# Probabilities times values of the token mixing: two 64-column matmuls per key block in place of one of 128 columns

### What is the reference?

```python
# A: 8 heads, window 128            B: 8 heads, block-sparse         C: 16 heads, dilated mixture
o = jnp.einsum('bkgnqs,bknsd->bkgnqd', p.astype(v.dtype), vb)                      # A
return (jnp.einsum('bhqrs,bhqrsd->bhqd', p_sel, v_sel)                             # B
        + jnp.einsum('bhqs,bhsd->bhqd', p[..., n_sel * MOBA_BLOCK:], v_own))
o = jnp.einsum('bhrnqs,bhrnsd->bhrnqd', (p / l).astype(v.dtype), vs)               # C, per pattern
...
y = jnp.concatenate([rmsnorm(oa, gain_a), rmsnorm(ob, gain_b), rmsnorm(oc, gain_c)], axis=-1)
return y @ w_out
```

### Which lines change?

For each key block, `mix` issued one matmul with all 128 value columns of the pair (both heads) stationary and all 128 columns of `pT` (both heads' tokens) moving. It gave 128 x 128 results, of which `outputs` reads two quarters: head 0's rows with head 0's tokens, head 1's rows with head 1's tokens. Now it issues two matmuls per block, one per head: 64 stationary columns, 64 moving columns, written to the 64 rows and 64 columns that `outputs` reads. Head 0 goes to PSUM rows 0 to 63, head 1 to rows 64 to 127, and the two alternate.

```diff
@@ -1023,11 +1023,13 @@
                     pe.wait_ge(k_raw_done, k_count(min(n, FIRST_C1 - 1)))
                 else:
                     pe.wait_ge(k_raw_done, 1)
-                _, bank, cols = o_at(n, 0)
-                at = ps[:, bank, cols.start:cols.start + P]
                 v, blocks = values(n), mixer_keys(n) // P
                 for b in range(blocks):
-                    last = mm(at, v[:, b, :], pT[:, feature_tile(b)], start=b == 0, stop=b == blocks - 1)
+                    for head in range(2):
+                        rows, bank, cols = o_at(n, head)
+                        first = b * P + head * OWN
+                        last = mm(ps[rows, bank, cols], v[:, b, rows], pT[:, first:first + OWN], start=b == 0,
+                                  stop=b == blocks - 1)
                 last.then_inc(mixed, 1)
```

### What did one profiled run look like?

One profiled execution on the slowest core, in us unless ns is written; L12 is line 12 of the kernel. 1 busy time (PEld: TensorE's weight loads), 2 busy tenths in 40 slices (PEclk: granted clock), 3 DMA queues, 4 the chain that ended last, 5 costly groups with the idle time before them and its releaser, 6 DMA issues.

```text
span 785.7 us, 9369 instructions; the slowest of 8 cores (779.5 to 785.7 us)
## 1 busy us (share of the span) xinstructions
PE 668.1 (85%) x4044; PEld 452.1 (58%) x4044; DVE 214.5 (27%) x387; ACT 172.9 (22%) x281; POOL 9.2 (1%) x22
## 2 busy tenths in 40 slices
PE   6999999999999999899899999766666666666775
PEld 4887787888887888677765766232323232323331
DVE  5844433435343324667522000000000000000000
ACT  6732423224322214444411100000000000000011
POOL 0000000000000000000000000000000000000000
PEclk9999999999999999999999999999999999999999
DMA  8996875636989568989989999999999999999994
GB/s 262 333 326 225 267 219 176 183 118 212 285 268 275 190 187 259 321 280 317 329 260 339 338 339 348 335 341 342 341 331 341 345 339 348 337 342 344 342 338 153
DMA packets 35915, 227.29 MB, mean 289 GB/s; under 512 B 4385, under 2 KB 4641, under 8 KB 9889
## 3 DMA queue, kind: packets, MB, share of 16 engines
q1 hardware_dynamic: 34706, 223.28, 86.1%
q0 software_dynamic: 1024, 3.15, 1.4%
q10 hardware_dynamic: 144, 0.26, 0.1%
HBM read 226.15 MB, written 0.52 MB: 288 GB/s over the span
## 4 chain that ended last, share of the span: by engine, by line
PE 46%; DMA 39%; DVE 4%; ACT 2%; issue 1%; SPq 0%; ACTq 0%
DMA raw<-stream 39%; PE ps L980 9%; PE ps L1104 9%; PE ps L982 9%; PE ps L981 9%; PE ps L1119 6%; PE ps L1030 1%; DVE slot L694 1%; ACT slot L465 1%; PE ps L1008 1%; DVE raw L700 1%; ACT slot L553 0%; DVE raw L845 0%; PE ps L1145 0%; PE ps L1299 0%
## 5 line engine op out<-in xcount | busy, mean ns | idle before, releaser
L1104 PE MATMUL ps<-raw,own 128*64 128x256 f32 x1728 | 207.5, 386 | 64.5 <-DMA raw<-stream 62.0
L1104 PEld LDWEIGHTS ps<-raw,own 128*64 128x64 f32 x1728 | 124.2, 137 | 145.1 <-DMA raw<-stream 77.0
L980 PE MATMUL ps<-slot 128*128 128x512 f32 (+2 forms) x432 | 162.9, 377 | 9.8 <-DVE slot L688 7.8
L982 PE MATMUL ps<-slot 128*128 128x512 f32 (+2 forms) x432 | 158.9, 368 | 0.0
L981 PE MATMUL ps<-slot 128*128 128x512 f32 (+2 forms) x432 | 158.8, 368 | 0.0
L1119 PE MATMUL ps<-raw 128*64 128x512 f32 x352 | 94.4, 610 | 28.7 <-DMA raw<-stream 28.6
L980 PEld LDWEIGHTS ps<-slot 128*128 128x128 f32 x432 | 82.4, 191 | 27.9 <-issue 15.7
L810 DVE TENSOR_TENSOR raw<-ps,rstd_tok 128x512 f32<-128x512 f32 x11 | 7.6, 692 | 316.2 <-PE ps L1239 316.2
L982 PEld LDWEIGHTS ps<-slot 128*128 128x128 f32 x432 | 82.3, 190 | 11.0
L981 PEld LDWEIGHTS ps<-slot 128*128 128x128 f32 x432 | 82.5, 191 | 9.9
L694 DVE TENSOR_TENSOR slot<-raw,slot 128x2048 fp32r<-128x2048 f32 x30 | 68.7, 2289 | 45.3 <-ACT slot L465 45.3
(11 more groups left out here) (146 smaller groups left out, 378.9 us busy)
## 6 DMA issues: line engine op xcount, KB each, us to landing
raw<-stream SPq DMA_DIRECT2D x200, 1024.0 KB, 30.7
raw<-stream SPq DMA_DIRECT2D x24, 256.0 KB, 13.8
raw<-x_keys SPq DMA_DIRECT2D x3, 1024.0 KB, 12.6
raw<-mem SPq DMA_DIRECT2D x4, 512.0 KB, 4.5
raw<-bias_table POOLq DMA_DIRECT2D x8, 192.0 KB, 6.0
raw<-x_keys SPq DMA_DIRECT2D x4, 256.0 KB, 5.4
raw<-bias_table POOLq DMA_DIRECT2D x4, 256.0 KB, 3.2
raw<-x_own SPq DMA_DIRECT2D x1, 512.0 KB, 13.9
```

The costliest lines, as they stand in the source:

```text
L980: mm(out, l_hi, r_hi, start=start, stop=False)
L982: return mm(out, l_lo, r_hi, start=False, stop=stop)
L1104: last = mm(ps[half_rows(half), bank, first:first + HALF], own[:, k, :], ring(v, raw=True)[:, cols], start=k == 0, stop=k == KT - 1)
```

### How long did it take before?

| | |
|---|---|
| time, median of 3 runs | 787.36 us (787.29 to 806.19) |
| profiled execution, span of the slowest core (core 4) | 785.7 us |
| all cores in it | 779.5 to 785.7 us |
| granted TensorE clock, mean of core 4 | 0.987 |
| PE (matmuls) busy | 668.1 us, 85% |
| PEld (weight loads) busy | 452.1 us, 58% |
| VectorE, ScalarE busy | 214.5 us, 172.9 us |
| moved by DMA | 227.29 MB, mean 289 GB/s |

### Faster or slower?

Change in run time: -0.33%.

The changed kernel took 783.56 us against 786.75 us for the kernel before. The ratio is 0.9967, with a 95% interval of 0.9955 to 0.998, so it is faster by 0.3%, or by 1.6 to 3.5 us. One run of each kernel was a slow one (806.19 and 832.51 us), and the ratio compares the fast runs alone, whose medians are 786.21 and 783.45 us. The prediction said 788.0 us, with 784.5 to 794.0 us as its range.

A forecast was written before the change was run, and what follows sets the result against it. TensorE was taken as the limit through the mixes, the stream later. Small records at 10.4 to 12.3 us against 10.7 us were summed as 0 to 2 us slower, taken as +0.6 us: 788.0 us, range 784.5 to 794.0.

The forecast's parts named there:

- Where the change acts and how it reaches the end: All mixes: TensorE sets the pace there, the stream from 460 to 620 us; a microsecond won moves the end about as much.
- The cost of a small record: Mixes: 54 to 64 ns for each of 192 small records, 10.4 to 12.3 us in all, against 10.7 us before.
- if the small ones overlap in their loads too, some 3 us are won: Mixes: small matmuls in alternating row halves also overlap in their weight loads, winning some 3 us, no more.
- The stationary width as what sets the cost of a wide record: Matmuls with 128 stationary columns: the weight load limits; 64 moving columns take 125 ns, one column 112 ns.
- its rival: Mixes: a record keeps 111 ns whatever its width; 96 more add 10.7 us, 798 us, within 2%; no separate chance given.
- No new wait: VectorE behind the mixes: it copies the same quarters, and nothing waits anew; no size given.

The follow-up runs named there:

- the first four experiments: One head after the other; 128 columns moving; 128 stationary with 64 moving; 32 columns moving. Ratios to the kernel before: 0.9997, 1.0028, 1.014, 1.0034.
- the kernel with 32 moving columns: Changed kernel with each mix matmul cut into two of 32 moving columns, row halves still alternating, 384 records; 789.80 us, ratio 1.0034 to the kernel before.

### Why the prediction missed, and what it had right

**The main cause of the gain** is that the two row halves work at the same time. With 64 stationary and 64 moving columns, a further record costs 58 ns when all of one head's records come before the other's ("heads in turn"), and 30 ns when the heads alternate; a record of the old form cost 110 ns. These record prices account for nearly the whole gain. A mix with the work directly behind it went from 2.77 to 2.35 us with four key blocks, 0.42 us less, where 8 records of 110 ns and 16 of 30 ns differ by 0.40 us; it became 0.32 us shorter with three blocks and 0.21 us with two, where the records give 0.30 and 0.20 us. Four mixes of each size make 3.8 us by these traces and 3.6 us by the record prices, and the stretch that holds these twelve of the sixteen mixes became 3.74 us shorter (199.45 to 195.71 us). Giving up the alternation alone cost 2.02 us of that. Some gain was left then because the halves overlap even in that order, in part: a four-block mix with its projection took 2.63 us, 0.28 us more than with alternating heads, and in its trace the starts of the records come twice as densely after the first 0.29 us, which fits a second head that starts that late and runs beside the first. In the timed runs the alternation decides: with the heads in turn the kernel took 787.25 us, no faster than before (ratio 0.9997, interval 0.9987 to 1.0008); alternating it took 783.56 us against 786.75 us (ratio 0.9967). The Trainium skill, page "TensorEngine Tiling (Array Packing)", section Key Properties, has it as a rule that different tiles can load weights and multiply in parallel; the 58 and 30 ns agree.

**Where the change acts and how it reaches the end: right.** The prediction had TensorE as the limit up to the last mix and the weight stream as the limit later, so that time won early is won at the end. In the traces of before and after the stretch is 3.74 us shorter, and the start of the cross-attention stays 3.72 us earlier (371.67 and 367.95 us). The timed gain is 1.6 to 3.5 us. That is a little less than the stretch gained, and the other edits show the same: with the heads in turn the stretch was 1.72 us shorter than before and the time no different, and with 64 stationary and all 128 columns moving the stretch was the same and the time 1.3 to 3.1 us longer. Why some time comes on top behind the stretch was not found. One detail was wrong: it counted all 16 mixes alike. The last four gave nothing; from 284.50 to 371.67 us and from 280.76 to 367.95 us it is 87.2 us in both, and there TensorE stands idle for part of the time behind VectorE and ScalarE.

**The cost of a small record: the step that failed.** The prediction took the weight load's 54 ns for 64 columns as the price of each of the 192 records, up to 64 ns, and arrived at 10.4 to 12.3 us against 10.7 us, hence at no gain; from its own terms the sum runs from 0.3 us faster to 1.6 us slower, which it gave as 0 to 2 us slower. 54 to 64 ns is the price in one half alone (58 ns measured). For two alternating halves it is half of that, 30 ns, plus about 0.14 us once a mix: 0.62 us for 16 records and 0.50 us for 12. The prediction named this case ("if the small ones overlap in their loads too, some 3 us are won") and did not make it the likely one, though the row for it lay there: 16 records of 64 stationary and 256 moving columns took 1.88 us in alternating halves, 118 ns each, barely more than a full-width record with half of their moving columns.

**The stationary width as what sets the cost of a wide record: right.** The prediction held that at 128 stationary columns narrower moving data wins nothing, because the weight load is the limit. With 128 stationary and 64 moving columns, two matmuls for each block, a record cost 112 ns, and the kernel took 798.74 us. Doubled records with nothing but narrower moving data lose 11 us. That it is the weight load which takes the 110 ns was not shown apart from the width. This is also the size that the prediction gave to its rival, 798 us, in which doubled records keep their 111 ns; the rival fell because the stationary side became narrow too.

**Not in the sum: the neighbours, a cost that moved.** The prediction priced the mixes alone. A query projection of 16 half-width records took 1.88 us behind the full-width mix and 1.73 us behind the half-width one; it did so with the heads alternating, with the heads in turn, and with all 128 columns moving, and stayed at 1.88 us with 128 stationary columns. So half-width work right behind full-width work takes about 0.15 us longer. This is no second gain. A four-block or three-block mix has full-width work in front of it and a half-width projection behind it, so it has one step from full to half width in the old form and one in the new. It stood between mix and projection, and stands in front of the mix now, as the 0.14 us in the mix that do not grow with the records. A step back to full width behaves likewise: a full-width matmul behind a two-block mix took 0.23 us when the mix was full width and 0.43 us when it was half width, and this step, too, only moved, from in front of the mix to behind it. A guess that the time depends on which half lies at the seam fell: with head 1 first the stretch was 197.65 us, with head 0 first 197.73 us. What TensorE does in that time was not tried. The Trainium skill, page "TensorEngine Tiling (Array Packing)", section Key Properties, says that changing the tiling mode drains TensorE; the 0.15 us fit a cost of such a kind, but no run here shows a drain.

**No new wait: right.** VectorE waited 29.9 us in all for the mixes, 33.3 us before, and its work stayed the same (214.5 us busy before, 214.3 us after).

### What carries over to other kernels?

If only diagonal blocks of a product are read, matmuls of half width were worth their doubled count here only when they alternated between the row halves: 30 ns a record against 58 ns in one half and 110 ns for the full width. Price them as two streams that run side by side, not as one queue, and look for a floor: below 64 moving columns (30 ns) a record got no cheaper (29 ns at 32). And read a change with its neighbours: a step from full to half width cost about 0.15 us wherever it stood. A projection that becomes 0.15 us shorter is no gain if the step, and its cost, now stands in front of the mix; only a change that leaves fewer such steps would win by it.

### What did the runs show beside this?

The time of a change in the middle can be measured far more sharply than the whole. The stretch with twelve mixes agrees within 0.05 us among the eight cores of an execution, where their spans differ by 4 to 6 us; it told the 195.71 us of alternating heads from the 197.73 us of heads in turn and the 199.45 us of before, while the timed interval alone is 2 us wide. But it tells only of itself. By the ratios, the changed kernel and the first four experiments took 1.1, 1.5, 2.2, 3.5 and 2.4 us more than the stretch alone would give.

The clock blurs what lies behind that stretch. TensorE has a pause near 320 us, where it waits for VectorE and ScalarE, and then the granted clock is lower for some microseconds, by an amount that differs from core to core. In the kernel with 32 moving columns, cores 0 and 6 (columns as in the stretches above: us, PE, PEld, DVE, ACT, POOL, PEclk, DMA share, GB/s):

```profile
315.00:325.00 10.00, 6.12 (x32) 5.00 (x30) 6.13 (x18) 6.03 (x15) 0.54 (x1) 0.95 1.00 324
325.00:335.00 10.00, 9.96 (x64) 9.67 (x65) 5.70 (x13) 3.42 (x6) 0.54 (x1) 0.54 0.86 293
```

```profile
315.00:325.00 10.00, 6.09 (x32) 5.13 (x31) 5.91 (x17) 6.92 (x15) 0.54 (x1) 0.86 0.99 314
325.00:335.00 10.00, 10.00 (x76) 8.22 (x76) 5.20 (x12) 2.52 (x6) 0.54 (x1) 0.80 0.91 301
```

On core 0 nearly the whole second slice was granted the lower level (0.54 is close to 1.2 of 2.4 GHz); PE had been busy 6.12 of 10 us ahead of it. On core 6 it was granted 0.80. A mix there, of the same 24 records, starts on core 0 in the chain as the first line below and on core 6 as the second:

```profile
329.25 1.43 PE ps L1033 x24
```

```profile
328.36 1.15 PE ps L1033 x24
```

At full clock the same mix takes 0.82 us (the three-block row of that kernel above). Between the second and the third mark core 0 took 90.42 us and core 6 88.58 us. So nearly 2 us of difference between cores of one execution come there with the clock, and other kernels of this study have it to some degree (87.11 to 88.52 us before the change, 87.12 to 88.44 us after). In the kernel with 32 moving columns no core escaped it. Whether that kernel makes a lower clock likelier was not tried; one profiled execution of each kernel does not say.
